# Group-diagonal S5 products in one layer: from tiles of 32 rows or columns of the array to masked full 128-row operands

### Which function is being tuned?

```python
S5_GROUPS, S5_GROUP, S5_STATE = 32, 16, 64
ug = u.astype(f32).reshape(Bsz, L, S5_GROUPS, S5_GROUP)
bu = jnp.einsum('blgh,gph->blgp', ug.astype(jnp.complex64), b_bar)      # input products
_, states = lax.associative_scan(combine, (a_seq, bu), axis=1)
c_mat = lax.complex(c_re.astype(f32), c_im.astype(f32))
y = jnp.einsum('blgp,ghp->blgh', states, c_mat).real + d.astype(f32) * ug  # output products
y = jax.nn.gelu(y.reshape(Bsz, L, S5_WIDTH))
```

### Which lines change?

A mask of ones on the group diagonal (`s5_mask`) is a new constant, loaded by ScalarE's queue. GpSimd builds, in every step, a full 128-column B (`bpad`, four blocks of 128 x 128: two pairs of groups, real and imaginary) and a full 128-column C (`cblk`) by multiplying with the mask. TensorE turns B in every step (four transposes into bank 3, copied by ScalarE), and the input and output products use all 128 rows and columns of the array; the output products of two steps add up in one PSUM accumulation. The transposes of C move from ahead of the norm's transposes to behind `hT_wait`, the first `keep_busy` grows from 13 to 29 matmuls, and one of four is new behind the norm's transposes. The zeroing of `cz` and `bpad` and the one-time copies of both go.

```diff
@@ -93,7 +93,8 @@
 CONST_COLS, CONST_N = side_by_side((("ident", P), ("ones", P), ("tri_incl", P), ("tri_strict", P),
                                     ("iota", SLOTS), ("group", EXPERTS), ("causal_mask", P), ("eps", 1),
                                     ("row", WINDOWS), ("row_1", WINDOWS)))
-STAGE_COLS, STAGE_N = side_by_side((("cos", TT * HALF), ("sin", TT * HALF), ("chunk_mask", TT * T)))
+STAGE_COLS, STAGE_N = side_by_side((("cos", TT * HALF), ("sin", TT * HALF), ("chunk_mask", TT * T),
+                                    ("s5_mask", JC * P)))
 
 
 def constants():
@@ -119,6 +120,12 @@
     seen = tok[None, :] // CHUNK <= tok[:, None] // CHUNK
     put("chunk_mask", np.where(seen, 0.0, -BIG).reshape(TT, P, T).transpose(1, 0, 2).reshape(P, -1))
     put("causal_mask", np.where(col <= row, 0.0, -BIG))
+    own = np.zeros((P, JC, P))
+    for i in range(JC):
+        for half in range(2):
+            at = (2 * i + half) * S5H
+            own[half * S5P:(half + 1) * S5P, i, at:at + S5H] = 1.0
+    put("s5_mask", own.reshape(P, -1))
     put("eps", np.full((P, 1), EPS))
     window_row = np.arange(P)[:, None] % WINDOW + WINDOW * np.arange(WINDOWS)[None, :]
     put("row", window_row)
@@ -445,10 +452,12 @@
         gT = ar(6152, 2 * KD, T)
         sg = ar(10248, S5C, T)
         hh = ar(11272, TT, MH, MD)
-        cz = ar(14856, 2, S5C, P)
-        bT = ar(15880, 2, S5C, P)
-        bpad = ar(16904, 2, S5J, 2 * S5H)
+        cT2 = ar(14856, 2, S5C, P)
+        bpad = ar(15880, 2, 2, P)
+        bT = ar(16392, 2, 2, P)
+        cblk = ar(16904, 2, 2, P)
         caug = ar(17416, MH, MVA)
+        s5_mask = ar(17932, JC, P)
         rot = XN[:, 0, :].rearrange("p (a j n) -> p a j n", a=2, j=2)
         z = XN[:, 1, :].rearrange("p (a j n) -> p a j n", a=2, j=2)
         (lre, lim, dt, xdt, th, kq, rad, sh, s1, cmn, c1, are, aim, den, ta, tb, cfre, cfim) = (
@@ -1009,23 +1018,16 @@
                 mm.then_inc(s["slabs_done"], 1)
 
             def mix():
-                keep_busy(3, 13)
+                keep_busy(3, 29)
+                turn_norm("mix")
+                keep_busy(3, 4)
+                hT_wait("mix")
                 pe.wait_ge(s["mix_loaded"], 16 * 7)
                 for ri in range(2):
                     for c in range(S5C):
-                        mm = pe.transpose(PS[:, ri, c * P:(c + 1) * P], c_rows[:, ri, c, :], ident)
+                        mm = pe.transpose(PS[:, 6 + ri, c * P:(c + 1) * P], c_rows[:, ri, c, :], ident)
                 mm.then_inc(s["ct_turned"], 1)
-                pe.wait_ge(s["bpad"], 1)
-                bp = bpad.rearrange("p a (c j) h -> p a c (j h)", c=S5C)
-                for ri in range(2):
-                    for c in range(S5C):
-                        mm = pe.transpose(PS[:, 2 + ri, c * P:(c + 1) * P], bp[:, ri, c, :], ident)
-                mm.then_inc(s["bt_turned"], 1)
-                turn_norm("mix")
-                hT_wait("mix")
-                pe.wait_ge(s["ct_act"], 1)
                 feature_slab(MIX0, hT, 0)
-                pe.wait_ge(s["bt_act"], 1)
                 for t in range(TT):
                     o = PS[:, 2, t * 2 * MH:(t + 1) * 2 * MH]
                     for k in range(KD):
@@ -1037,15 +1039,16 @@
 
                     c = q // 2
                     pe.wait_ge(s["states"], q + 1)
+                    pe.wait_ge(s["cb_ready"], q + 1)
                     if q == 0:
                         pe.wait_ge(s["if_dve"], 1)
                     if q >= 2 and q % 2 == 0:
                         pe.wait_ge(s["y_dve"], c)
-                    for ri in range(2):
-                        for jj in range(2):
-                            rows = slice((2 * q + jj) % JC * 2 * S5H, ((2 * q + jj) % JC + 1) * 2 * S5H)
-                            mm = pe.matmul(PS[rows, 2, c % 2 * T:(c % 2 + 1) * T], cz[:, ri, c, rows], st8[:, ri, jj, :],
-                                           start=(ri == 0), stop=(ri == 1), skip_group_check=True, tile_position=(0, rows.start))
+                    for jj in range(2):
+                        for ri in range(2):
+                            mm = pe.matmul(PS[:, 2, c % 2 * T:(c % 2 + 1) * T], cblk[:, ri, jj, :], st8[:, ri, jj, :],
+                                           start=(q % 2 == 0 and jj == 0 and ri == 0), stop=(q % 2 == 1 and jj == 1 and ri == 1),
+                                           skip_group_check=True)
                     mm.then_inc(s["y_step"], 1)
 
 
@@ -1094,24 +1097,31 @@
                         token_slab(n, hT, 0, 1 + q)
                     else:
                         feature_slab(n, hT, 1 + q)
+                    pe.wait_ge(s["bpad"], q + 1)
                     if q == 0:
                         pe.wait_ge(s["evac0"], 1)
                         pe.wait_ge(s["evac1"], 1)
+                        pe.wait_ge(s["ct_act"], 1)
                     else:
+                        pe.wait_ge(s["bt_act"], q)
+                    for ri in range(2):
+                        for jj in range(2):
+                            mm = pe.transpose(PS[:, 3, (ri * 2 + jj) * P:(ri * 2 + jj + 1) * P], bpad[:, ri, jj, :], ident)
+                    mm.then_inc(s["bt_turned"], 1)
+                    if q:
                         outputs(q - 1)
+                    pe.wait_ge(s["bt_act"], q + 1)
+                    if q:
                         pe.wait_ge(s["bu_read"], q)
                     for ri in range(2):
                         for jj in range(2):
-                            rows = slice((2 * q + jj) % JC * 2 * S5H, ((2 * q + jj) % JC + 1) * 2 * S5H)
-                            mm = pe.matmul(PS[:, 4 + jj, ri * T:(ri + 1) * T], bT[rows, ri, c, :], uT[rows, c, :], start=True, stop=True,
-                                           tile_position=(rows.start, 0))
+                            mm = pe.matmul(PS[:, 4 + ri, jj * T:(jj + 1) * T], bT[:, ri, jj, :], uT[:, c, :], start=True, stop=True)
                     mm.then_inc(s["bu_mm"], 1)
                     if q in gates_between:
                         gates_between[q]()
 
                 pe.wait_ge(s["evac0"], 9)
                 pe.wait_ge(s["evac1"], 9)
-                pe.wait_ge(s["vaug_ones"], 1)
                 for h in range(MH):
                     mm = pe.matmul(PS[:, h // 2, h % 2 * MVA:(h % 2 + 1) * MVA], kw[:, h, :], vaug[:, 0, h, :], start=True, stop=True)
                 mm.then_inc(s["c_mm"], 1)
@@ -1444,19 +1454,10 @@
             def mix():
                 act.wait_ge(s["e_ready"], 1)
                 norm("first_out", ready=4 * TT)
+                at, n = STAGE_COLS["s5_mask"]
+                act.dma_start(s5_mask, a["stage_const"][:, at:at + n].rearrange("p (i n) -> p i n", i=JC)).then_inc(s["stage_loaded"], 16)
                 norm("mix", ready=5 * TT)
-                act.wait_ge(s["ct_turned"], 1)
-                act.wait_ge(s["cz_zero"], 1)
-                for ri in range(2):
-                    for d in range(2):
-                        rows = slice(d * S5P, (d + 1) * S5P)
-                        own = lambda v: v.rearrange("p (k g h) -> p k g h", g=2, h=S5H)[:, :, d, :]
-                        last = act.activation(own(cz[rows, ri].rearrange("p c n -> p (c n)")), own(PS[rows, ri, :]), ACT.Copy,
-                                              scale=(1.0, -1.0)[ri])
-                last.then_inc(s["ct_act"], 1)
                 hT_upper("mix", ["mix_norm_g_2"])
-                act.wait_ge(s["bt_turned"], 1)
-                act.activation(bT.rearrange("p a c n -> p a (c n)"), PS[:, 2:4, :], ACT.Copy).then_inc(s["bt_act"], 1)
 
                 def slab_evac(i, copy):
 
@@ -1469,12 +1470,21 @@
 
                 pair = lambda v, b: v[:, 2 * b:2 * b + 2, :]
                 bank = lambda b: PS[:, b, :].rearrange("p (f n) -> p f n", f=2)
+                act.wait_ge(s["ct_turned"], 1)
+                act.activation(cT2[:, 0], PS[:, 6, :].rearrange("p (c n) -> p c n", c=S5C), ACT.Copy)
+                act.activation(cT2[:, 1], PS[:, 7, :].rearrange("p (c n) -> p c n", c=S5C), ACT.Copy, scale=-1.0).then_inc(s["ct_act"], 1)
                 slab_evac(0, lambda b: act.activation(pair(uT, b), bank(b), ACT.Copy))
 
                 act.wait_ge(s["if_dve"], 1)
                 step(act.activation(fab, ifs[:, :, MH:], ACT.Abs))
                 step(act.activation(fab, fab, ACT.Exp, scale=-1.0))
                 act.activation(fab, fab, ACT.Ln, bias=ones[:, 0:1]).then_inc(s["lf_act"], 1)
+
+                def bt_copy(q):
+                    act.wait_ge(s["bt_turned"], q + 1)
+                    if q:
+                        act.wait_ge(s["bu_mm"], q)
+                    act.activation(bT[:, :, :, :].rearrange("p a j n -> p (a j n)"), PS[:, 3, :], ACT.Copy).then_inc(s["bt_act"], 1)
 
                 def gelu(c):
                     act.wait_ge(s["y_dve"], c + 1)
@@ -1499,6 +1509,7 @@
```

(33 more changed lines are left out.)

### Where does the old version spend its time?

One profiled execution on the slowest core, in us unless ns is written; L12 is line 12 of the kernel. 1 busy time (PEld: TensorE's weight loads), 2 busy tenths in 40 slices (PEclk: granted clock), 3 DMA queues, 4 the chain that ended last, 5 costly groups with the idle time before them and its releaser, 6 DMA issues.

```text
span 1802.2 us, 23159 instructions
## 1 busy us (share of the span) xinstructions
PE 1676.7 (93%) x9571; PEld 1062.6 (59%) x9571; DVE 452.6 (25%) x962; ACT 229.9 (13%) x500; POOL 94.0 (5%) x163
## 2 busy tenths in 40 slices
PE   8899998988899899999999988899999999999998
PEld 7655444444447767554444444485776776588853
DVE  4211111111122313221111111338762202134411
ACT  2110000000021311100000000211220212100000
POOL 2200000000000000940000000000000000000000
PEclk9999999999999999999999999999999999999999
DMA  9699999999995124999999999963223442344400
GB/s 333 235 406 427 427 426 427 424 427 425 427 406 181 73 94 163 406 426 427 427 425 426 426 426 425 380 233 113 98 106 129 163 140 94 105 141 157 170 24 23
DMA packets 104279, 504.09 MB, mean 280 GB/s; under 512 B 16698, under 2 KB 42651, under 8 KB 71451
## 3 DMA queue, kind: packets, MB, share of 16 engines
q1 hardware_dynamic: 102811, 498.90, 69.1%
q10 hardware_dynamic: 1408, 4.36, 0.6%
HBM read 502.19 MB, written 1.05 MB: 279 GB/s over the span
## 4 chain that ended last, share of the span: by engine, by line
PE 56%; DMA 32%; DVE 7%; issue 2%; ACT 2%; SPq 1%; POOL 0%; DVEq 0%; POOLq 0%
DMA ring<-in_w_up 31%; PE PS L763 12%; PE PS L1232 8%; PE PS L997 4%; PE PS L1242 4%; PE PS L1008 4%; PE PS L806 3%; PE PS L1174 3%; PE PS L714 2%; PE PS L1164 2%; PE PS L1155 2%; PE PS L982 2%; PE PS L792 1%; PE PS L649 1%; ACT XN L1289 1%
## 5 line engine op out<-in xcount | busy, mean ns | idle before, releaser
L763 PE MATMUL PS<-ring,arena 128*64 128x256 f32 x4096 | 465.1, 381 | 65.2 <-DMA ring<-in_w_up 52.7
L763 PEld LDWEIGHTS PS<-ring,arena 128*64 128x64 f32 x4096 | 295.3, 137 | 256.6 <-DMA ring<-in_w_up 72.7
L806 PE MATMUL PS<-ring,arena 128*64 128x512 f32 x1024 | 233.9, 598 | 1.1 <-ACT arena L1352 1.1
L1748 DVE TENSOR_TENSOR arena<-PS,arena 128x256 f32<-128x256 f32 x64 | 27.2, 424 | 735.6 <-ACT arena L1346 735.6
L806 PEld LDWEIGHTS PS<-ring,arena 128*64 128x64 f32 x1024 | 68.2, 136 | 157.7 <-issue 157.7
L1232 PE MATMUL PS<-hT,ring 128*128 128x256 f32 x704 | 152.2, 379 | 0.6 <-issue 0.6
L1232 PEld LDWEIGHTS PS<-hT,ring 128*128 128x128 f32 x704 | 133.7, 190 | 18.9 <-issue 0.8
L792 PE MATMUL PS<-arena,hT 64*128 64x512 f32 x512 | 127.2, 615 | 1.9 <-ACT arena L1361 1.9
L997 PE MATMUL PS<-hT,ring 128*128 128x256 f32 x448 | 99.7, 384 | 3.8 <-ACT arena L1490 2.5
L997 PEld LDWEIGHTS PS<-hT,ring 128*128 128x128 f32 x448 | 85.7, 192 | 16.6 <-issue 3.5
L1352 ACT ACTIVATE arena<-PS 128x256 f32<-128x256 f32 x64 | 24.6, 384 | 521.1 <-PE PS L779 521.1
(11 more groups left out here) (375 smaller groups left out, 1329.5 us busy)
## 6 DMA issues: line engine op xcount, KB each, us to landing
ring<-in_w_gate SPq DMA_DIRECT2D x64, 2048.0 KB, 25.5
ring<-in_w_up SPq DMA_DIRECT2D x64, 2048.0 KB, 25.6
ring<-in_w_down SPq DMA_DIRECT2D x64, 2048.0 KB, 24.6
ring<-in_f_w_up SPq DMA_DIRECT2D x22, 1024.0 KB, 6.5
ring<-in_w_in SPq DMA_DIRECT2D x9, 2048.0 KB, 14.5
ring<-in_f_w_down SPq DMA_DIRECT2D x5, 2048.0 KB, 7.8
ring<-in_x_wkv SPq DMA_DIRECT2D x4, 2048.0 KB, 8.5
ring<-in_wo SPq DMA_DIRECT2D x2, 2048.0 KB, 13.4
```

Of the source, the lines that this page charges most:

```text
L763: mm = pe.matmul(PS[half * WINDOW:(half + 1) * WINDOW, bank, m * half_f:(m + 1) * half_f], xw[bank][:, k, :], mat[:, k, half * half_f:(hal ...
L806: mm = pe.matmul(PS[half * WINDOW:(half + 1) * WINDOW, 3, :], hidT[:, w, k * WINDOW:(k + 1) * WINDOW], mat[:, k, half * 512:(half + 1) * 5 ...
```

### How fast was the old version?

| | |
|---|---|
| time, median of three runs | 1804.58 us |
| the profiled execution's own time | 1804.14 us |
| its span in the trace | 1802.2 us |
| TensorE busy | 1676.7 us (93%) |
| VectorE busy | 452.6 us (25%) |
| ScalarE busy | 229.9 us (13%) |
| GpSimd busy | 94.0 us (5%) |
| chain that ended last | TensorE 56%, DMA 32%, VectorE 7%, ScalarE 2% |

### What happened to the run time?

New time over old: 1.0098, so slower.

The changed kernel took 1822.74 us (median of four runs, 1820.31 to 1825.03) against 1804.70 us (median of four): 1.0098 times the time before, 95% interval 1.0086 to 1.0110, so 18 us slower.

What follows compares the result with a forecast made beforehand. The prediction took TensorE, in program order, to set the mix stage's pace. Added times of 1.0 + 2.1 + 9.8 + 3.7 + 0.7 = 17.3 us on 1804.70 us led to 1822 us, range 1814 to 1826, slower at 0.93.

Steps and rivals of the forecast that it cites:

- full-size products: Mix stage, TensorE: small S5 products no longer run side by side; four take 1.76 us, outputs 0.78 more, inputs 0.70 more.
- The five steps with a steady pace (2, 3, 4, 6, 7): Mix steps where TensorE pays the full growth for products and new transposes: 1.95 us each, 9.8 in all.
- The copies of B: ScalarE's copies of bT in the mix steps: most should hide behind a slab; about 0.6 us each, an estimate.
- Step 5: Copy 0.6, inputs 1.76 and key transposes 0.5 us come behind ScalarE's whole gate evacuation; next slab starts 3.7 us later.
- The start: Ahead of the first slab: eight transposes now stand between hT and that slab, adding 1.0 us.
- Steps 0 and 1: First two mix steps: TensorE's 1.38 us wait for VectorE's convolution absorbs part of the growth; about 2.1 us stay.
- The last outputs: Output products at the end of the mix stage: they add 0.7 us at full size.
- The way to "no slower": Products cost by columns alone, transposes vanish in TensorE's waits, start wins about 1 us: 1803.5 us; faster 0.03, within 0.2% 0.04.
- GpSimd's masking: GpSimd's work in each of the eight mix steps: it should hide behind a slab.

### Why the prediction came out near, and where its terms missed

The prediction was 1822 us against 1822.74 measured; direction, cause and total held, but four of its five terms were mis-sized (the last by 0.3 us), and their errors cancelled. That the total came within 1 us is luck. In what follows the layer is the stretch of the mixing layer from its first warm-up matmul to the start of the GLU slab behind the last output products.

**Main cause: full-size products.** The prediction said that the small S5 products overlap today, since each uses only part of the array, and that at full size they no longer do. Shown: with 32-row and 32-column tiles put back and all else as in the changed kernel, a group of four products fell from 1.73 to 1.05 us, and the layer from 197.7 to 189.8 us, against 181.5 before the change. This is the largest part of the loss, 7.9 of 16.2 us. That overlap makes the tiles cheap, not their size, is shown too: four products on one and the same tile of 32 rows took 1.92 us, on one tile of 64 rows 1.92 and on one tile of 64 columns 1.87. And the trace shows the overlap itself: in a group on two tiles of 32 rows the first two instructions started within 0.03 us, on one tile the second had not started after 0.31 us. The Trainium skill, "TensorEngine Tiling (Array Packing)", section Key Properties, says that different tiles can load weights and multiply in parallel; the traces agree, 1.05 us on two tiles against 1.92 on one. The same section of the Trainium skill says that changing the tiling mode drains TensorE. That fits the 0.15 to 0.2 us by which a group on one tile, between slabs and products of another form, costs more than one at full size; the drain itself was not measured.

**The five steps with a steady pace (2, 3, 4, 6, 7)**: predicted 1.95 us each, 9.8 in all (0.78 and 0.70 for the products and 0.5 for the transposes make 1.98). They paid 1.2 to 1.8, 8.0 in all. The products and transposes came near their prices (step 4: 0.74, 0.67 and 0.44 us more). The missing part came back around them, at the changes between full-size and tiled work, which the prediction left out: in step 4 the slab started 13.90 us ahead of the transposes, where slab and tiled output products had stood 13.99 apart, and the full-size work behind the input products took 1.72 us to the next slab in place of 1.83. In step 2 a wait of 0.36 us for the states, there before the change, is gone.

**The copies of B**: the prediction had most of them hide behind a slab. They stand between a step's transposes and its input products, and hid behind the output products, now longer: in step 4 the copy ran from 1278.26 to 1278.86 us, the output products from 1277.77 to 1279.49. In step 0, which has no output products ahead of it, TensorE waited 0.69 us for the copy, and with tiled products put back 0.24 us in steps 2 and 3.

**Step 5**: predicted 3.7 us (its own terms make 3.5), measured 5.0. The wait was named rightly: the copy of B stands behind ScalarE's gate evacuation, and TensorE waited 4.30 us for it. The miss is what came behind: the prediction priced the input products at 1.76 us and the key transposes at 0.5, at full clock. The granted clock fell to 0.65 on the mean of 1303 to 1307 us, part of it at the lower of its two levels (1.2 GHz, not 2.4), behind that idle time of 4.30 us, and they took 2.84 and 0.85 us from start to start, 1.4 more. Moving that one copy ahead of the exponents' wait took 5.0 us off the layer and kept the clock at full speed.

**The start**: predicted 1.0 us for eight transposes between hT (the layer's normed input, turned) and the first slab, measured 0.1. They are there, 0.9 us. But behind the longer warm-up the granted clock stood at 1.00 up to the first slab (it was 0.86), and the norm's sixteen transposes took 1.97 us in place of 2.53; they also began 0.3 us sooner, so that hT was ready 0.8 us earlier, counted from the first warm-up matmul. The prediction left the warm-up out; no run changed it alone.

**Steps 0 and 1, and the end**: 2.1 predicted and measured. Step 0 paid 1.9 of it; in step 1 the wait of 1.38 us for VectorE's convolution, gone now, took up all but 0.2, as predicted. The last outputs cost 1.0 us, not 0.7. The layer adds up to 16.2 us, not 17.3. Another 0.8 us of the traces' difference lies ahead of the layer, where nothing was changed; the traces of all nine kernels reach it between 1159.33 and 1164.32 us.

**The other parts.** The way to "no slower" (a product costs by its columns alone) falls with the 1.05 and 1.73 us for the same 256 columns. GpSimd's masking stayed off TensorE's path: it takes 1.4 us for two operations, and no wait of TensorE in the eight steps ended at GpSimd. With tiled products and the early copy together the kernel took 1811.43 us, 1.0016 times before (1.0000 to 1.0033). Of what is left, traces with and without the transposes and copies of B put 0.5 to 0.74 us on these in each of steps 3, 4 and 7, where TensorE sets the pace; the timed runs could not confirm that, as both medians were 1811.4 us. What makes up the rest stays open.

### What carries over to other kernels?

Before block-diagonal products are widened to the full array, look at whether they use different tiles next to each other: four float32 products of 256 columns took 1.05 us on two tiles in turn and 1.73 us at full size. When a copy is moved into a loop, check it at the step where its engine is already the late one; there it stands behind everything that engine owes, and the wait can cost the clock of what follows (here 4.30 us of waiting, then a granted clock of 0.65 on the mean of 4 us).

### What did the runs show of the hardware?

- The order of tiled products mattered less than expected: two products of one tile behind each other, then two of the other, took 1.05 us a group like those in turn. An overlap with the nearest neighbour alone would have given about 1.5, an estimate: four products at two instructions of 0.22 us each (as in a slab) make 1.76, less one of the three overlaps that bring products in turn down to 1.05. In the trace two instructions of that blocked group started within 0.02 us, and on one tile never so close; so the second tile's first product did not wait until both products of the first tile had started. Only when all four used one tile did they take 1.9 us.
- A change between full-size and tiled work cost about 0.1 us: 13.99 us from a slab's start to tiled output products and 13.90 to full-size transposes, 1.83 us for the work behind tiled input products and 1.72 behind full-size ones.
- Waits of TensorE with the same length did not always end alike: after 2.50 us in step 5 the kernel before ran its slab in 14.05 us at a granted clock of 1.00, while after 2.32 us the kernel with tiled products and the early copy took 15.74 us, and after 2.87 us the one that also left out the transposes of B in steps 1 to 7 took 15.74 too. What decides between them stays open.
